# Hybrid decoder step: three RMS norms applied behind the matmuls instead of ahead of them

## The diff under test

The three later norms (both feed-forward blocks and the odd projection) no longer scale x by the inverse root ahead of the matmuls. x is multiplied by the gain alone, split, and fed to the matmuls. The inverse root, 1056 values replicated over 128 partitions, is made from a matmul of ones with the summed squares, a square root on ScalarE and a reciprocal on VectorE, and is multiplied in behind the matmuls: VectorE multiplies the gate rows ("lift") before SiLU, GpSimd multiplies the SiLU rows by it, which serves for the up rows, and VectorE takes the odd projection's thirds out of PSUM with it, where ScalarE copied them. The stage before already splits rows 0 to 6 and the first weights of the next stage, for which the last output tile and the first hidden tile have their passes in another order. The last two down weights are loaded into the rooms of gate and up.

```diff
+                if m in (2, 3):
+                    kind = "GU"[m - 2]
+                    sp.wait_ge(split, m - 1)
+                    sp.dma_start(f.raw[kind].rearrange("p (k n) -> p k n", k=KD),
+                                 f.source[kind][:, 0:P].rearrange("(k p) n -> p k n", p=P)
+                                 ).then_inc(f.raw_in[kind], 16)
...
+                if m == KD - 1:
+                    for k in range(KD):
+                        last = one(m, wh, low_in, k, k == 0, False)
+                    last.then_inc(low_read, 1)
                 for k in range(KD):
                     if m == 0:
                         pe.wait_ge(split, k + 1)
-                    cols = slice(k * P, (k + 1) * P)
-                    last = split_passes(g, pe, 4 * (m % 2), wh[:, m % 2, cols], wl[:, m % 2, cols], g.hh[:, k, :],
-                                        g.hl[:, k, :], k == 0, k == KD - 1)
+                    one(m, wh, high_in, k, k == 0 and m < KD - 1, False)
+                    if m < KD - 1:
+                        one(m, wh, low_in, k, False, False)
+                    last = one(m, wl, high_in, k, False, k == KD - 1)
                 last.then_inc(made, 1)
...
+                if m in (3, 4):
+                    kind = "GU"[m - 3]
+                    act.wait_ge(f.raw_in[kind], 16)
+                    act.copy(f.wh[kind][:, :], f.raw[kind]).then_inc(f.rounded[kind], 1)
                 if m >= 2:
                     if m == 2:
                         act.wait_ge(split, KD)
                     act.wait_ge(added, m - 1)
-                    square(act, m - 2)
-            for m in range(KD - 2, KD):
-                act.wait_ge(added, m + 1)
-                square(act, m)
+                    norm.high(act, m - 2)
+                    norm.square(act, m - 2, squares)
+            act.wait_ge(added, KD - 1)
+            act.wait_ge(w_split, KD)
+            norm.high(act, KD - 2)
+            norm.square(act, KD - 2, squares)
...
+                if m == KD - 1:
+                    dve.wait_ge(low_read, 1)
+                    for k in range(5):
+                        norm.low(dve, k)
...
+def deferred_norm(g, which, tag):
...
+    def high(act, k):
+        act.activation(g.hh[:, k, :], g.xt[:, k, :], ACT.Copy, scale=gain[:, k:k + 1]).then_inc(n.rounded, 1)
+
+    def low(dve, k):
+        dve.wait_ge(n.rounded, k + 1)
+        dve.scalar_tensor_tensor(out=g.hl[:, k, :], in0=g.xt[:, k, :], scalar=gain[:, k:k + 1],
+                                 in1=g.hh[:, k, :].bitcast(F32), op0=ALU.mult, op1=ALU.subtract).then_inc(n.lowered, 1)
...
+    def sums(pe, total):
+        pe.wait_ge(summed, KD)
+        for b, (lo, hi) in enumerate(((0, 512), (512, 1024), (1024, T))):
+            last = pe.matmul(g.ps[:, 5 + b, 0:hi - lo], g.c("ones"), total[:, lo:hi], start=True, stop=True)
         last.then_inc(spread_out, 1)
+    def root(act, to, eps):
+        replicated = bass.AP(g.ps[:, 5, 0:1].tensor, g.ps[:, 5, 0:1].offset, [list(g.ps[:, 5, 0:1].ap[0]), [1, T]])
+        act.wait_ge(n.eps_set, 1)
+        act.wait_ge(spread_out, 1)
+        act.activation(to, replicated, ACT.Sqrt, scale=1.0 / D, bias=eps).then_inc(rooted, 1)
+
+    def invert(dve, to, root_of):
+        dve.wait_ge(rooted, 1)
+        dve.reciprocal(to, root_of).then_inc(n.inverted, 1)
+
...
...
+            def load_last(half):
+
+                kind = "GU"[half]
+                sp.wait_ge(split[kind], 2 * CHUNKS)
+                src = source["D"][(CHUNKS - 1) * 2 * P:CHUNKS * 2 * P, half * 512:(half + 1) * 512]
+                sp.dma_start(raw[kind].rearrange("p (k n) -> p k n", k=2), src.rearrange("(k p) n -> p k n", p=P)
+                             ).then_inc(raw_in[kind], 16)
...
+            def hidden_first():
+
+                pe.wait_ge(split["G"], 1)
+                for k in range(KD):
+                    pe.wait_ge(norm.rounded, k + 1)
+                    one("G", wh, g.hh, k, k == 0, False)
+                    one("G", wl, g.hh, k, False, False)
+                norm.sums(pe, total)
+                for k in range(KD):
+                    pe.wait_ge(norm.lowered, k + 1)
+                    last = one("G", wh, g.hl, k, False, k == KD - 1)
+                last.then_inc(made["G"], 1)
...
-                pe.wait_ge(split["D"], 2 * c - 1 + half)
+                room = "GU"[half] if tail else "D"
+                pe.wait_ge(split[room], 2 * CHUNKS + 1 if tail else 2 * c - 1 + half)
...
+            def scale(f):
+                pool.wait_ge(silu, f + 1)
+                pool.tensor_tensor(gate, gate, inverse, ALU.mult).then_inc(scaled, 1)
...
-                act.wait_ge(made["G"], f + 1)
+                act.wait_ge(lifted, f + 1)
                 if not first:
                     act.wait_ge(joined, f)
-                act.activation(thirds(gate), g.ps[:, 0:3, 0:THIRD], ACT.Silu).then_inc(silu, 1)
+                act.activation(gate, lift_to, ACT.Silu).then_inc(silu, 1)
...
+            norm.high(act, KD - 1)
+            norm.square(act, KD - 1, squares)
+            norm.root(act, root, eps[:, :])
...
+            if following:
+                high("D", 2 * CHUNKS - 2)
+                act.wait_ge(scaled, 2 * CHUNKS)
+                act.wait_ge(hid_low, 2 * CHUNKS)
+                for k in range(KD - 1):
+                    act.wait_ge(added, 8 * CHUNKS - 7 + k)
+                    following.high(act, k)
+                    if k < KD - 2:
+                        following.square(act, k, squares)
...
+            def lift(f, first=False):
+                dve.wait_ge(made["G"], f + 1)
+                if first:
+                    dve.wait_ge(norm.inverted, 1)
+                else:
+                    dve.wait_ge(silu, f)
+                dve.tensor_tensor(thirds(lift_to), g.ps[:, 0:3, 0:THIRD], thirds(inverse), ALU.mult).then_inc(lifted, 1)
+
             def join(f, first=False):
-                dve.wait_ge(silu, f + 1)
+                dve.wait_ge(scaled, f + 1)
...
+            norm.low(dve, 5)
+            norm.low(dve, 6)
+            norm.add(dve, KD - 2, squares, total)
+            norm.low(dve, 7)
+            norm.add(dve, KD - 1, squares, total)
+            norm.invert(dve, inverse, root)
...
+            low("D", 2 * CHUNKS - 2)
+            add_one(CHUNKS, 0, 0)
+            add_one(CHUNKS, 0, 1)
+            dve.wait_ge(made["U"], 2 * CHUNKS)
+            following.low(dve, 0)
+            add_one(CHUNKS, 0, 2)
+            following.low(dve, 1)
...
+                    for k in range(KD):
+                        pe.wait_ge(norm.lowered, k + 1)
                         for c in range(3):
-                            last = third(m, c, k)
+                            last = one(wh_first, g.hl, k, c, False, k == KD - 1)
                             if k == KD - 1:
                                 last.then_inc(made, 1)
+                    norm.sums(pe, total)
...
+            norm.high(act, KD - 1)
+            norm.square(act, KD - 2, squares)
+            norm.square(act, KD - 1, squares)
+            norm.root(act, root, g.eps[:, :])
             high(1)
...
+            def take(m, c):
+
+                n = 3 * m + c
+                prompt = SEQ - 2 * THIRD
+                inv = inverse_early if m < ZF - 1 else inverse
+                dve.wait_ge(made, n + 1)
+                src = g.ps[0:width(m), n % RING, 0:THIRD]
...
+                if c < 2:
+                    dve.tensor_tensor(dst[:, at + c * THIRD:at + (c + 1) * THIRD], src, by, ALU.mult).then_inc(copied, 1)
...
+            norm.low(dve, 6)
+            norm.low(dve, 7)
+            for k in range(3, KD):
+                norm.add(dve, k, squares, total)
+            norm.invert(dve, inverse_early, root)
+            dve.wait_ge(norm.inverted, 1)
             low(1)
...
+            for m in range(NF):
+                if m == UF:
+                    dve.wait_ge(u_cleared, 1)
+                if m == ZF - 1:
+                    dve.wait_ge(moved, 1)
+                if m == ZF:
+                    dve.wait_ge(dt_turned, 1)
+                if m >= ZF + 1:
+                    dve.wait_ge(z_turned, 3 * (m - ZF))
+                take(m, 0)
+                if m == 1:
+                    place_history()
+                    dve.wait_ge(padded, 1)
+                    dve.wait_ge(taps_in, 16 * (CW + 1))
+                if 1 <= m <= MT:
+                    convolve(m - 1, 0, 2)
+                take(m, 1)
+                if m + 2 < NF:
+                    low(m + 2)
+                if 1 <= m <= MT:
+                    convolve(m - 1, 2, CW)
+                take(m, 2)
...
```

More of the change, by code:

```diff
@@ L245, in build_program @@
             halves(even, "ffn0")
-            stage_project_out(g, ins["w_out_even"][0], "oe", reload=True)
-            stage_ffn(g, 0)
-        free_semaphores(g)
+            f = ffn_rooms(g, 0, even)
+            f.norm = deferred_norm(g, 2, "n1")
```

(287 more changed lines are left out.)

159 lines of the change are left out of this document (70 added, 89 removed).

## What the kernel has to compute

```python
def rmsnorm(x, g):
    xf = x.astype(f32)
    return xf * lax.rsqrt(jnp.mean(xf * xf, -1, keepdims=True) + EPS) * g

def swiglu(h, wg, wu, wd):
    return (jax.nn.silu(h @ wg) * (h @ wu)) @ wd
...
    # even l: x += even_mixer(rmsnorm(x, norm_mix[l])) @ w_out_even
    # odd  l: x += odd_mixer(rmsnorm(x, norm_mix[l])) @ w_out_odd
    # every l: x += swiglu(rmsnorm(x, norm_ffn[l]), w_gate[l], w_up[l], w_down[l])
```

## Where the time went without the edit

| | |
|---|---|
| median of 3 runs | 3063.32 us (3061.34 to 3069.65) |
| profiled execution, its own time | 3063.89 us |
| span of its profile | 3062.1 us |
| TensorE busy | 2862.9 us, 93% of the span |
| VectorE busy | 1382.6 us, 45% |
| ScalarE busy | 729.5 us, 24% |
| GpSimd busy | 387.2 us, 13% |
| granted TensorE clock, mean | 0.955 |

### Profiler output for the unedited kernel

How to read it: one execution, slowest core, us unless ns; L and a number is a source line. 1 busy time by engine, 2 the same in 40 slices (tenths; PEclk the granted TensorE clock), 3 DMA queues, 4 the chain that set the end, 5 groups by cost and what they waited for, 6 DMA issues and landing times. The chain is left out here.

```text
span 3062.1 us, 39350 instructions
## 1 busy us (share of the span) xinstructions
PE 2862.9 (93%) x16611; PEld 2634.2 (86%) x16611; DVE 1382.6 (45%) x1886; ACT 729.5 (24%) x1397; POOL 387.2 (13%) x352
## 2 busy tenths in 40 slices
PE   6989999898798999999999799887889999999998
PEld 5967787675498999999999699754889999999997
DVE  5589887882224332333233553375342332323334
ACT  4433233543112111111111233212221111111110
POOL 2267134122201000000000100060010000000000
PEclk8999999999899999999999799966989999999999
DMA  5023453042411211111110311111111112111111
GB/s 176 15 90 116 122 164 104 17 143 72 146 32 49 61 43 42 42 42 51 53 42 28 97 31 44 33 71 31 56 48 43 42 42 63 42 42 42 42 49 64
DMA packets 226340, 193.86 MB, mean 63 GB/s; under 512 B 23067, under 2 KB 185135, under 8 KB 226025
## 3 DMA queue, kind: packets, MB, share of 16 engines
q1 hardware_dynamic: 218577, 168.94, 18.5%
q0 software_dynamic: 7584, 22.30, 2.3%
HBM read 155.33 MB, written 35.73 MB: 62 GB/s over the span
## 5 line engine op out<-in xcount | busy, mean ns | idle before, releaser
L2210 DVE TENSOR_TENSOR xt<-ps,xt 128x1056 f32<-128x1056 f32 x176 | 221.1, 1256 | 204.0 <-PE ps L1994 204.0
L1994 PE MATMUL ps<-ffn_high,f_whG 128*128 128x352 f32 x1056 | 230.1, 326 | 13.0 <-DVE ffn_low L1921 8.6
L1994 PE MATMUL ps<-f_hidh,f_whD 128*128 128x352 f32 x1056 | 228.5, 324 | 9.9 <-DVE f_wlD L2189 9.9
L1994 PE MATMUL ps<-ffn_low,f_whG 128*128 128x352 f32 x1056 | 229.6, 326 | 0.0
L1994 PE MATMUL ps<-ffn_low,f_whU 128*128 128x352 f32 x1056 | 228.7, 324 | 0.0
L1994 PE MATMUL ps<-f_hidh,f_wlD 128*128 128x352 f32 x1056 | 228.7, 324 | 0.0
L1994 PE MATMUL ps<-f_hidl,f_whD 128*128 128x352 f32 x1056 | 228.1, 324 | 0.0
L1994 PE MATMUL ps<-ffn_high,f_whU 128*128 128x352 f32 x1056 | 227.8, 323 | 0.0
L1994 PE MATMUL ps<-ffn_high,f_wlG 128*128 128x352 f32 x1056 | 227.5, 324 | 0.0
L1994 PE MATMUL ps<-ffn_high,f_wlU 128*128 128x352 f32 x1056 | 226.6, 323 | 0.0
L1116 PE MATMUL ps<-pe_wh,even_high 128*128 128x512 f32 (+1 forms) x504 | 204.8, 406 | 12.6 <-POOL pe_wl L817 12.5
(11 more groups left out here) (507 smaller groups left out, 4894.8 us busy)
## 6 DMA issues: line engine op xcount, KB each, us to landing
pe_raw<-in_w_in_even_dram SPq DMA_DIRECT2D x56, 256.0 KB, 3.4
ht_even<-in_w_gate_dram SPq DMA_DIRECT2D x22, 512.0 KB, 5.1
ht_even<-in_w_up_dram SPq DMA_DIRECT2D x22, 512.0 KB, 6.4
ht_even<-in_w_down_dram SPq DMA_DIRECT2D x22, 512.0 KB, 3.9
ht_odd<-in_w_gate_dram SPq DMA_DIRECT2D x22, 512.0 KB, 5.1
ht_odd<-in_w_up_dram SPq DMA_DIRECT2D x22, 512.0 KB, 5.9
ht_odd<-in_w_down_dram SPq DMA_DIRECT2D x22, 512.0 KB, 3.9
xt_spill<-xt SPq DMA_DIRECT2D x16, 528.0 KB, 6.5
```

The costliest lines, as they stand in the source:

```text
L1994: last = pe.matmul(g.ps[0:out_rows, b0 + c, 0:THIRD], lhs, rhs[:, c * THIRD:(c + 1) * THIRD], start=(first and n == 0), stop=(final and n ...
L2210: dve.tensor_tensor(xv, g.ps[:, 3 * (m % 2):3 * (m % 2) + 3, 0:THIRD], xv, ALU.add).then_inc(added, 1)
```

## Expected

TensorE was taken to bound the kernel, busy 199 of 200 us in the feed-forward loop, with gains in seams and down-weight waits. 16 + 16 + 15 + 12 - 4 = 55 us, so 3008 us, range 2990 to 3026 us.

## Measured

New time over old: 0.9895, so faster.

The changed kernel takes 3032.79 us (median, 3030.08 to 3037.9), the kernel before 3065.82 us beside it: a ratio of 0.9895, 95% interval 0.9873 to 0.9916, some 33 us less. The profile's span is 3028.3 us where it was 3062.1 us. VectorE is busy for 1522.9 us (1382.6 before), GpSimd for 470.9 us (387.2), TensorE for 2852.2 us (2862.9).

The account below looks back on a forecast made before the run.

Parts of the forecast that it names:

- The two seams into the feed-forward stages: From the last output-projection addition to the first hidden matmul: TensorE goes on once the addition ends, 16 us saved in each.
- The down weights: Feed-forward stages: four waits for the last down weights, 9.9 us, go; slow matmuls behind them give another 2 or 3 us.
- The work added inside the feed-forward loop: A VectorE product per hidden tile and GpSimd's product fit in idle time; if VectorE came late, 75 us would be lost.
- The reciprocal: Odd projection, ahead of the second group's low weights on VectorE: an estimated 6 us for 1056 elements; TensorE stands about 10 us.
- The seam into the odd projection: Last down addition to first projection matmul: first group can start near 1726; some 15 us remain saved after the reciprocal's wait.
- the 4 us allowed for new stalls: Allowance subtracted from the summed savings for new stalls from the added work: 4 us.
- VectorE's takes of the odd projection: Odd projection: VectorE's added takes fit in idle time, with 4 us allowed for new stalls from all added work.

## Looking back

### Why the prediction had the direction right and the size wrong

The forecast was 3008 us, 55 us less than before; measured were 3032.79 us, 33 us less and outside the range of 2990 to 3026 us.

**The two seams into the feed-forward stages: right.** Forecast were 16 us for each, 15 us up to the first hidden matmul and 1 us behind it, since TensorE need no longer stand while x is scaled and split. The stretches up to the first hidden matmul became 16.1 and 15.0 us shorter. Between the last addition and the first hidden matmul 1.7 us are left where there were 16.9 us.

**The down weights: right in kind, and a little less than forecast.** With the last two weights loaded into the rooms of gate and up, the four waits, 9.9 us together, went. The two feed-forward stages became 6.2 and 5.1 us shorter, 11.3 us together. The forecast had 12 us for waits and slow matmuls, and the 1 us per stage of the first hidden tile falls into the same stretches, so 14 us.

**The work added inside the feed-forward loop: free, as forecast.** Each of 44 hidden tiles now has a VectorE product of 1.26 us, a SiLU of 1.1 us and a GpSimd product of 2.5 us in a row. That is 5 us in the 11.7 us in which TensorE makes the up rows (24 groups of three matmuls, one group every 0.49 us). In the loop TensorE waits for another engine only for 0.3 us once in each stage, for VectorE among the last down products; two pauses of 0.7 us in the second stage follow no release that the profile shows. Both stages got shorter.

**The reciprocal: right.** It was forecast as an operation of about 6 us in front of the second group's weights in VectorE's order, with a wait of about 10 us. It takes 6.75 us, and TensorE's wait is 10.6 us:

```profile
1722.02 6.75 DVE L1963 RECIPROCAL ht_even<-ht_even 128x1056 f32<-128x1056 f32 x1 [7.07 <-ACT ht_even L1959]
1728.80 1.23 DVE L2739 TENSOR_TENSOR op_wl_second<-od_up,op_wh_second 128x1024 fp32r<-128x1024 f32 x1
```

That is 6.4 ns per element, 6753 ns by 1056, where the product of two tensors of this size takes 1.26 us. The Trainium skill ("VectorE: DVE Perf Modes", section "First, the fixed hardware budget") says that the reciprocal is an iterative divide with a repeat count of 8. The direction agrees with the trace; eight times the product's 1.26 us would be 10 us, an estimate from that count, and the measured 6.75 us decides. With the split of those weights moved ahead of root and reciprocal, and the other fault below mended as well, the kernel took 3000.76 us against 3010.58 us: the place of the reciprocal cost 9.8 us. It was seen beforehand, so it is no part of the miss.

**The seam into the odd projection: right by itself.** Forecast were 15 us net, with a start right behind the last addition and some 10 us given back at the reciprocal, and 11 us with the 4 us allowed for new stalls. The seam gave 24.1 us. With only the order of ScalarE's copies mended, the stage took 2.8 + 221.5 us from the last addition on, against 26.9 + 210.0 us before the change: 12.6 us less. In the changed kernel as it is, it took 2.8 + 241.6 us, 7.5 us more than before.

**The step that failed: the added work, with "VectorE's takes of the odd projection" in it, "fits in idle time; I allow 4 us for new stalls".** The takes do fit: with the last two of the convolution's four taps left out for the prompt, VectorE was busy for 10 instead of 15 of 25 us, and TensorE's waits stayed at 9.5, 2.4 and 2.3 us. But the new stalls of this stage came to about 20 us, not 4 us, and load was not what made them. The forecast asked whether engines have idle time, and did not follow the order of their waits. In the change, TensorE turns each group's tail (the last 59 columns of its rows, kept as the state of the convolution) one group later than before. ScalarE's program still asks for that tail first, and only then copies rows that were turned long ago. ScalarE so stands until TensorE has ended its group, and TensorE, which needs those rows' banks, stands for ScalarE: a ring of two waits, six times.

**The main cause of the missing time is this ring.** It costs 14.2 us of waits, and the granted clock in 50 us of its stretch was 0.92 and 0.88, where it is 1.00 without the ring, which is an estimated 5 us (25 us by 0.08 and by 0.12). With only ScalarE's order altered, so that the copies come ahead of the tail, these waits went to nothing, the clock was at 1.00 there, and the kernel took 3010.58 us instead of 3032.79 us. These 22 us are nearly all of the 25 us between forecast and measurement; in the two profiles the odd projection alone shrank by 20 us, from 241.6 to 221.5 us. The Trainium skill ("PSUM — Partial Sum Buffer", section "Engine vs sequencer instructions") has "ScalarE/VectorE/GpSimdE queues are strict FIFO"; the trace agrees: ScalarE's copies had their input ready a group earlier and ran only behind the tail's copy, after 11.86 us of standing.

The 3 us that are left lie within what runs differ by: the stages ahead of the change, the same in all of these kernels, took from 829.9 to 834.0 us in their profiles. Why the clock fell in just those stretches wasn't tried; only that it came back to 1.00 there when the waits went.

### What to carry to other kernels

When a change delays one product of an engine by a round, follow every consumer of it: an in-order engine that asks first for the late thing holds back all that stands behind it, ready or not. Put the copies that free a shared buffer ahead of waits for the newest result, and look at each engine's idle time and what ended it, not only at its busy share; here the engine that closed the ring was busy for a quarter of the time. And put a long operation on the way to a result behind the short ones that the next matmuls need.

### What the runs showed of the hardware

- Waits that return cost more than their length. In the changed kernel five waits of up to 2.4 us ahead of the transposes, one per group, came with a granted clock of 0.92 and 0.88 in two stretches of 25 us. The 48 transposes took 79.1 us from first to last instead of 63.0 us, 16.1 us more for 11.9 us of waits.
- The same pause doesn't always have the same clock behind it. The seam into the odd projection shows TensorE's wait of 3.49 us in the changed kernel and with the weights' split alone moved, and the 15 us from 1705 us on had a granted clock of 1.00 in the first and of 0.79 in the second. The first matmuls of three took 0.72 us in the one and 1.22 us in the other, so they ran at about full and at about half speed. What decides it wasn't tried.
- The reciprocal of 128 x 1056 elements took 6.75 us on VectorE, 6.4 ns per element of a partition, more than five times the 1.26 us of a product of two tensors of this size.
